# A hybrid decoder layer on eight cores: repeated waits left out, and five places in the order of work changed

### Which function is being tuned?

```python
h = rmsnorm(x, norm_mix_g)
c_val, c_gate, qkv, z, b_in, a_in = split(h @ w_in)                    # 3080 columns
glu = c_val * sigmoid(c_gate)
conf = silu(layernorm(causal_dwconv(glu, 31 taps)))                    # over 512 channels
q, k, v = split(silu(causal_dwconv(qkv, 4 taps)));  q, k = l2norm(q), l2norm(k)
beta = sigmoid(b_in);  g = -exp(a_log) * softplus(a_in + dt_bias)
o, S = gated_delta_chunked(q, k, v, g, beta, S0)     # decay = exp(gc_i - gc_j), a triangular solve per chunk
x = x + concat(conf, rmsnorm(o) * silu(z)) @ w_out
gate, val = split(causal_dwconv(rmsnorm(x) @ w_up, 3 taps))
x = x + (silu(gate) * val) @ w_down
x = x + (p @ w_ple) * sigmoid(x @ w_ple_gate)
y = rmsnorm(x, norm_final_g)                         # and the last rows of each convolution and S as new states
```

### What was edited?

- `Passed` wraps each engine's `wait_ge` and leaves out a wait for a semaphore value that the same engine has already waited for or passed. All waits of all five programs go through it (the many lines that differ by the name alone are left out below).
- On TensorE, waits for drained banks and for the convolutions' head rows are put in the middle of the projection ahead (`kc` 2 to 5), ahead of the convolution that needs them. The down product's first pass waits, group of weights by group, for the gated rows of that group alone. The semaphore `dgf` becomes a fifth count of `uhead`. On ScalarE and VectorE some pairs of waits change places.
- The banks of LayerNorm's mean and square are let go at piece 4 instead of 3.
- The second pass of the conformer convolution in the block of five tiles goes from behind projection 6 to behind 9, 10 and 11.
- From block 1 on, the first tile's decay and its exponential go from behind projections 10 and 11 to behind 8 and 9, where LayerNorm's logarithm is. In block 0 they stay.
- The norm of the fifth row tile of the last block goes from between the down products to behind the gate products (`ple`).
- The result rows (`fin`) of blocks 0 to 2 come one tile later, the last two behind the first two output products of the next block.

```diff
@@ projections @@
     conv = {g: [("cconv", b, 0, g)] for g in range(4)} if b else {}
     if b and passes(b) > 1:
-        conv[6] = [("cconv", b, 1, g) for g in range(4)]
+        conv.update({9: [("cconv", b, 1, 0)], 10: [("cconv", b, 1, 1)], 11: [("cconv", b, 1, 2), ("cconv", b, 1, 3)]})
...
-        if c in (10, 11):
-            yield ("decay" if c == 10 else "dexp", b, tile_order(b)[0])
+        if c in ((8, 9) if b else (10, 11)):
+            yield ("dexp" if c % 8 == (1 if b else 3) else "decay", b, tile_order(b)[0])
@@ ffn_units @@
+def late_fin(b):
+
+    return 2 if b < LASTB else 1
...
     late = []
+    fifth = extra[-4:] if b + 2 <= LASTB and sum(BLOCKS[b + 2]) % 2 else []
+    extra = extra[:len(extra) - len(fifth)]
...
-        out.append((40, [("ple", b, t, 0)]))
+        out.append((40, [("ple", b, t, 0)] + (fifth[t] if t < len(fifth) else [])))
     out.append((40, [("ple", b, 0, 1)]))
     for t in range(1, nt):
-        out.append((40, [("finsq", b, t - 1), ("finrstd", b, t - 1), ("ple", b, t, 1), ("fin", b, t - 1)]))
-    out.append((0, [("finsq", b, nt - 1), ("finrstd", b, nt - 1), ("fin", b, nt - 1)]))
+        out.append((40, [("finsq", b, t - 1), ("finrstd", b, t - 1), ("ple", b, t, 1)] + [("fin", b, t - late_fin(b))] * (t >= late_fin(b))))
+    out.append((0, [("finsq", b, nt - 1), ("finrstd", b, nt - 1)] + [("fin", b, nt - 1)] * (late_fin(b) == 1)))
@@ schedule @@
         order = norm_order_last(nt) if b == LASTB else norm_order(nt)
+        fins = [("fin", b - 1, t) for t in range(sum(BLOCKS[b - 1]) - 2, sum(BLOCKS[b - 1]))] if b else []
         for step in order[:nt]:
             for kind, t in step:
                 yield ("wout", b, t) if kind == "wout" else (kind, b, t, "ffn")
+            if fins:
+                yield fins.pop(0)
@@ @@
+class Passed:
+
+
+    def __init__(self, engine):
+        self.engine = engine
+        self.value = {}
+
+    def wait_ge(self, s, v):
+
+        if v > self.value.get(id(s), 0):
+            self.value[id(s)] = v
+            self.engine.wait_ge(s, v)
@@ pe_program @@
     def pe_program(pe):
+        pe_at = Passed(pe)
...
             banks.take(key, readers, ring)
-            wait_bank(*key)
+            pe_at.wait_ge(*bank_ready(*key))
...
                         ins = pe.matmul(o[:, 0:c1 - c0], lhsT=w[:, kc, (c % 4) * 128:(c % 4 + 1) * 128], rhs=hta(c0, c1)[:, kc, :], start=kc == 0, stop=kc == 7)
+                        if r == 0 and c in (4, 8, 12) and 2 <= kc < 5:
+                            pe_at.wait_ge(*drained("qkv", b, c - 6 + kc, last_range(b)))
+                        if r == 0 and c in (4, 8, 12) and kc == 5:
+                            pe_at.wait_ge(*done("qhead", b, c - 1))
+                        if r == 0 and c == 0 and b and 2 <= kc < 5:
+                            pe_at.wait_ge(*drained("gluv", b, kc - 2, last_range(b)))
+                        if r == 0 and c == 0 and b and kc == 5:
+                            pe_at.wait_ge(*done("cbp_head", b))
...
             elif kind == "qconv":
...
-                for c in cs:
-                    pe.wait_ge(*done("qhead", b, c))
+                pe_at.wait_ge(*done("qhead", b, cs[-1]))
...
-            elif kind == "ln" and u[2] == 3:
+            elif kind == "ln" and u[2] == 4:
                 for name in ("lnm", "lnq"):
                     banks.held.discard(banks.of[(name, b, u[3])][0])
...
                         ins = pe.matmul(o[:, 0:c1 - c0], lhsT=wbuf(("wu", b, i))[:, kc, q * 128:(q + 1) * 128], rhs=htf(c0, c1)[:, kc, :], start=kc == 0, stop=kc == 7)
+                        if r == 0 and q == 3 and kc == 4:
+                            pe_at.wait_ge(*done("uhead", b, i, 4))
+                        if r == 0 and q == 0 and i and kc in (2, 4):
+                            pe_at.wait_ge(*drained("up", b, i - 1, kc // 2, last_range(b)))
...
             elif kind == "fconv":
...
-                pe.wait_ge(*done("dgf", b, i))
-                for q in range(4):
-                    pe.wait_ge(*done("uhead", b, i, q))
+                pe_at.wait_ge(*done("uhead", b, i, 4))
...
             elif kind == "down":
                 h, g, t = u[2], u[3], u[4]
                 k0, nk = ((0, 8), (8, 8), (16, 6))[g]
-                if h == 0 and g == 0 and t == 0:
-                    for i in range(11):
+                if h == 0 and t == 0:
+                    for i in range(k0 // 2, (k0 + nk) // 2):
                         for r in range(len(rngs(b))):
-                            pe.wait_ge(*drained("fconv", b, i, 2, r))
-                            pe.wait_ge(*drained("fconv", b, i, 3, r))
+                            pe_at.wait_ge(*drained("fconv", b, i, 2, r))
+                            pe_at.wait_ge(*drained("fconv", b, i, 3, r))
@@ act_program @@
             elif kind == "lvl":
                 t, lvl = u[2], u[3]
-                if lvl >= 3:
-                    act.wait_ge(*filled("rup", b, t, lvl - 3) if lvl > 3 else filled("lT", b, t, lvl))
+                if lvl > 3:
+                    act_at.wait_ge(*filled("rup", b, t, lvl - 3))
```

More of the change, by code:

```diff
@@ L881, in pe_program @@
                 if lvl == 1:
-                    pe.wait_ge(*drained("at", b, t))
+                    pe_at.wait_ge(*drained("at", b, t))
                 else:
-                    pe.wait_ge(*drained("lT", b, t, lvl - 1))
-                    pe.wait_ge(*drained("lP", b, t, lvl - 1))
+                    pe_at.wait_ge(*drained("lT", b, t, lvl - 1))
+                    pe_at.wait_ge(*drained("lP", b, t, lvl - 1))
                 for h in range(4):
@@ L918, in pe_program @@
                 TT = Rm[0]
-                pe.wait_ge(*drained("rup", b, t, levels(b, t)))
-                pe.wait_ge(*drained("tmv", b, t))
-                pe.wait_ge(*done("kbe", b, t))
+                pe_at.wait_ge(*drained("rup", b, t, levels(b, t)))
+                pe_at.wait_ge(*drained("tmv", b, t))
+                pe_at.wait_ge(*done("kbe", b, t))
                 o = take("u", b, t, ring=ring_of("delta", b))
@@ L931, in pe_program @@
                 t = u[2]
-                pe.wait_ge(*drained("w", b, t))
-                pe.wait_ge(*done("S_bf", *((b, t - 1) if t else (b - 1, BLOCKS[b - 1][0] - 1) if b and BLOCKS[b - 1][0] else (0, -1))))
+                pe_at.wait_ge(*drained("w", b, t))
+                pe_at.wait_ge(*done("S_bf", *((b, t - 1) if t else (b - 1, BLOCKS[b - 1][0] - 1) if b and BLOCKS[b - 1][0] else (0, -1))))
                 o = take("v", b, t, ring=ring_of("delta", b))
@@ L962, in pe_program @@
                 ov = take("v", b, t, h)
-                pe.wait_ge(*done("S0b_lo", h))
-                pe.wait_ge(*done("S0b_hi", h))
-                pe.wait_ge(*done("wTx", h))
+                pe_at.wait_ge(*done("S0b_lo", h))
+                pe_at.wait_ge(*done("S0b_hi", h))
+                pe_at.wait_ge(*done("wTx", h))
                 for s in range(16):
@@ L990, in pe_program @@
                 if t == 0:
-                    pe.wait_ge(*mixed(b))
-                pe.wait_ge(*drained("ot", b, t))
+                    pe_at.wait_ge(*mixed(b))
+                pe_at.wait_ge(*drained("ot", b, t))
                 for h in range(2):
@@ L1087, in act_program @@
     def act_program(act):
+        act_at = Passed(act)
         sig_readers = []
@@ L1226, in act_program @@
                 t = u[2]
-                act.wait_ge(*filled("dB", b, t))
-                act.wait_ge(*done("cf_ngc", b))
+                act_at.wait_ge(*filled("dB", b, t))
+                act_at.wait_ge(*done("cf_ngc", b))
                 if inverse_before(b, t):
-                    act.wait_ge(*drained("kk", *inverse_before(b, t)))
+                    act_at.wait_ge(*drained("kk", *inverse_before(b, t)))
                 for h in range(4):
@@ L1324, in act_program @@
                 t = u[2]
-                act.wait_ge(*done("xple", b, t, 1))
-                act.wait_ge(*junk_users[-1])
+                act_at.wait_ge(*done("xple", b, t, 1))
+                act_at.wait_ge(*junk_users[-1])
                 junk_users.append(done("fss", b, t))
@@ L1330, in dve_program @@
     def dve_program(dve):
+        dve_at = Passed(dve)
         hb_reader = [None, None]
@@ L1334, in hb_free @@
             if hb_reader[i]:
-                dve.wait_ge(*hb_reader[i])
+                dve_at.wait_ge(*hb_reader[i])
         for u in schedule():
@@ L1353, in dve_program @@
                 t, w = u[2], u[3]
-                dve.wait_ge(*drained("down", b, 1, t))
+                dve_at.wait_ge(*drained("down", b, 1, t))
                 hb_free(t % 2)
@@ L1401, in dve_program @@
                     if c >= SLOTS:
-                        dve.wait_ge(*qconv_done(b, c - SLOTS))
-                        dve.wait_ge(*done("qsave", b, c - SLOTS))
+                        dve_at.wait_ge(*qconv_done(b, c - SLOTS))
+                        dve_at.wait_ge(*done("qsave", b, c - SLOTS))
                     elif b:
```

(14 more changed lines are left out.)

586 lines of the change are left out of this document (293 added, 293 removed).

### Where does the old version spend its time?

One profiled execution on the slowest core, in us unless ns is written; L12 is line 12 of the kernel. 1 busy time (PEld: TensorE's weight loads), 2 busy tenths in 40 slices (PEclk: granted clock), 3 DMA queues, 4 the chain that ended last, 5 costly groups with the idle time before them and its releaser, 6 DMA issues.

```text
span 1532.5 us, 40308 instructions; the slowest of 8 cores (1520.8 to 1532.5 us)
## 1 busy us (share of the span) xinstructions
PE 1198.0 (78%) x14318; PEld 654.6 (43%) x14318; DVE 736.8 (48%) x1362; ACT 566.3 (37%) x1127; POOL 367.6 (24%) x872
## 2 busy tenths in 40 slices
PE   3786434977988888876998959766898898799896
PEld 1344333433444444433444535533454443455442
DVE  3433667423556455243665536232666556343225
ACT  2452232245445233354444133336455323233104
POOL 3521432113334211104233102003333211212000
PEclk9886766997999999978999979977999999899998
DMA  7842126532545596524564866213444388455461
GB/s 146 154 80 48 59 110 147 98 61 51 97 94 93 117 181 164 95 39 75 99 112 104 160 149 143 54 30 63 84 84 84 63 153 208 72 105 100 75 120 69
DMA packets 31342, 154.80 MB, mean 101 GB/s; under 512 B 3888, under 2 KB 9008, under 8 KB 17328
## 3 DMA queue, kind: packets, MB, share of 16 engines
q0 software_dynamic: 18720, 113.94, 42.6%
q1 hardware_dynamic: 12432, 38.30, 7.4%
HBM read 251.33 MB, written 15.55 MB: 174 GB/s over the span
## 4 chain that ended last, share of the span: by engine, by line
PE 64%; issue 13%; ACT 9%; DVE 8%; POOL 2%; DMA 2%; DVEq 0%; ACTq 0%; POOLq 0%; SPq 0%
PE pb L1014 19%; PE pb L1053 10%; PE pb L732 8%; PE pb L1001 4%; PE pb L818 3%; PE pb L1036 3%; PE pb L1079 2%; PE pb L717 2%; PE pb L721 2%; PE pb L706 1%; PE pb L841 1%; PE pb L887 1%; PE pb L906 1%; ACT sig L1309 1%; PE pb L753 1%
## 5 line engine op out<-in xcount | busy, mean ns | idle before, releaser
L1014 PE MATMUL pb<-hTf,wr 128*128 128x512 bf16 x1408 | 336.4, 386 | 6.1 <-issue 3.2
L1014 PEld LDWEIGHTS pb<-hTf,wr 128*128 128x128 bf16 x1408 | 132.5, 99 | 153.9 <-issue 26.2
L1053 PE MATMUL pb<-wr,uniA 128*128 128x512 bf16 x704 | 166.5, 389 | 12.8 <-DVE uniA L1686 7.9
L732 PE MATMUL pb<-hTa,wr 128*128 128x512 bf16 x512 | 146.9, 443 | 23.5 <-ACT sig L1209 16.5
L1053 PEld LDWEIGHTS pb<-wr,uniA 128*128 128x128 bf16 x704 | 68.0, 100 | 89.5 <-issue 20.5
L1255 ACT ACTIVATE PTm<-pb 128x512 bf16<-128x512 f32 x98 | 58.4, 596 | 106.1 <-PE pb L887 106.0
L732 PEld LDWEIGHTS pb<-hTa,wr 128*128 128x128 bf16 x512 | 53.4, 111 | 99.5 <-issue 64.9
L1686 DVE SCALAR_TENSOR_TENSOR uniA<-pb,consts_sb,sig 128x512 bf16<-128x512 f32 x88 | 62.0, 746 | 65.2 <-ACT sig L1309 65.2
L706 PE MATMUL pb<-ident_b,hb 128*128 128x128 bf16 x408 | 36.5, 243 | 60.3 <-DVE hb L1363 49.3
L1548 DVE CAST Pm<-pb 128x512 bf16<-128x512 f32 x81 | 55.5, 686 | 50.7 <-PE pb L892 50.7
L1739 POOL DMA_DIRECT2D wr<-w_up x44 | 26.2, 596 | 223.2 <-PE pb L1014 158.0
(11 more groups left out here) (350 smaller groups left out, 2201.3 us busy)
## 6 DMA issues: line engine op xcount, KB each, us to landing
wr<-w_up POOLq DMA_DIRECT2D x44, 1024.0 KB, 8.7
wr<-w_in POOLq DMA_DIRECT2D x24, 1024.0 KB, 9.5
wr<-w_down POOLq DMA_DIRECT2D x16, 1024.0 KB, 9.1
wr<-w_pg POOLq DMA_DIRECT2D x8, 1024.0 KB, 10.1
y_p<-uniC SPq DMA_DIRECT2D x16, 512.0 KB, 3.1
uniC<-x_p SPq DMA_DIRECT2D x13, 512.0 KB, 7.6
uniA<-x_p SPq DMA_DIRECT2D x13, 512.0 KB, 19.4
wr<-w_down POOLq DMA_DIRECT2D x8, 768.0 KB, 8.1
```

Of the source, the lines that this page charges most:

```text
L732: ins = pe.matmul(o[:, 0:c1 - c0], lhsT=w[:, kc, (c % 4) * 128:(c % 4 + 1) * 128], rhs=hta(c0, c1)[:, kc, :], start=kc == 0, stop=kc == 7)
L1014: ins = pe.matmul(o[:, 0:c1 - c0], lhsT=wbuf(("wu", b, i))[:, kc, q * 128:(q + 1) * 128], rhs=htf(c0, c1)[:, kc, :], start=kc == 0, stop=k ...
L1053: ins = pe.matmul(bank("down", b, h, t), lhsT=act_rows(t * 128, t * 128 + 128)[:, k0 + kk, :], rhs=wbuf(("wd", b, h, g))[:, kk, :], start= ...
```

### How long did it take before?

| | |
|---|---|
| time, median of 3 runs | 1533.6 us (1532.16 to 1535.95) |
| profiled execution's own time | 1533.59 us |
| span of the profiled core (slowest of 8) | 1532.5 us (cores 1520.8 to 1532.5) |
| TensorE matmuls busy | 1198.0 us, 78% |
| VectorE / ScalarE / GpSimd busy | 736.8 / 566.3 / 367.6 us |
| chain that ended last | PE 64%, issue 13%, ACT 9%, DVE 8% |
| mean granted TensorE clock of the cores | 0.902 to 0.908 of full speed |

### What happened to the run time?

Faster: a run takes 5.2% less time than it did.

The kernel after takes 1453.3 us (median of 4 runs, 1451.9 to 1454.9) against 1532.9 us before: ratio 0.948, 95% interval 0.946 to 0.950, or 80 us less, where 24 were forecast. The time lies outside the range of 1491 to 1528.

What follows compares the result with a forecast made beforehand. TensorE was taken to bound the kernel, busy 1198.0 of 1532.5 us. Gains of 7 + 9 + 5 + 8 + 3 + 1 = 33 us, less some 9 for other engines' waits, gave 1510 us, range 1491 to 1528.

Steps and rivals of the forecast that it cites:

- The moved fifth norm: Last block's fifth row tile norm, moved behind the gate products: together with the result rows, perhaps 1 us gained.
- moved result rows: Result rows issued later: together with the fifth norm, perhaps 1 us gained.
- The hold of the LayerNorm banks: Banks reserved one piece longer, so the next projection needn't wait for ScalarE's mean copy: 8 of 16.5 us gained.
- the earlier decay: First decay beside the logarithm takes ScalarE work from the projections' end, where TensorE waits 11.6 us: 3 us gained.
- Waits ahead of the down products: Down products no longer wait for the last gated rows: 9 us gained of 7.9 and 2.59 us together.
- The FFN convolutions: Waits between matmul groups there, dropped if passed or moved into mid-projection: 7 of 17.7 us gained.
- The second convolution pass: Last block's conformer convolution, stopping three times for about 2.4 us; spread between projections, 5 us gained.
- The deduction of 9 us: Other engines' waits that end last once TensorE's stops go: some 9 us taken off the summed gain.

### Why was the prediction wrong?

The main cause: the stalls of TensorE fell by 79.7 us (393.3 to 313.6, mean of the cores, from the intervals between weight loads over 0.42 us). 70 us of that is time in which it stood, 10 us is 512-column matmuls that no longer ran at the lower of its two clock levels (45.3 us before, 35.7 after). 34 us of the gain came from fewer and better placed wait instructions (with the waits' change alone the ratio was 0.978), 46 from the order of work and the turn of the banks: put back one at a time in the new kernel, the fifth norm cost 10 us, LayerNorm's short hold 17, and decay and convolution pass together 14. I forecast 24 us less. The direction was right and most of what I named was there, but every large term of the sum was too small, the fifth norm was put at next to nothing without a reason, and one mechanism, the turn of the ring of banks, was not seen. Two more errors worked the same way: I deducted 9 us for waits that would end last then, and I priced stops by their length alone, while a stretch at half the clock often followed them.

- **The moved fifth norm was put at under 1 us; it is 10.** This is a failed reading. I put it with the moved result rows at "perhaps 1". It is the norm of the fifth row tile of the last block; with it alone put back between the down products the changed kernel took 1463.4 us. In the kernel before, the load of its rows was issued at 879.37 us, after nearly all down products, and took 11.2 us; the list of TensorE's waits had one of 12.8 us for this norm. With the norm put back the stage of the down products took 64.0 us instead of 48.9, and the one behind it 25.2 instead of 29.1. I never asked which of the norms' waits the change would move.
- **The turn of the bank ring was not seen: 13 to 17 us.** PSUM's banks are dealt out in turn. Holding two of them for a piece longer does more than spare the next unit a wait. It shifts who gets which bank from there on. Before, the output products of blocks 1 and 3 took the bank of the very last gate product and stood 4.4 and 4.7 us until ScalarE had read it; with the matmuls at half the clock behind, it was 6.2 us each. With nothing changed in the old kernel but that bank, it took 1515.7 us, 17 us less, 12.9 of them these stalls. In the changed kernel the shift in blocks 1 and 2 comes from the hold: with the hold undone it took 1468.8 us, and their stalls were back, but not block 3's. This gain and that of the hold, next, are one gain in part and do not add.
- **The hold of the LayerNorm banks, put at 8 us, is worth 17, but mostly not where I looked.** I expected it at the projection that waits for ScalarE's copy of the mean. But in blocks 2 and 3 the earlier decay stands ahead of that projection, takes a LayerNorm bank first when the hold is undone, and does the waiting. So the hold undone left the projections as they were; it cost 7.4 us at output products and 6.9 us at the decays of blocks 2 and 3.
- **Waits ahead of the down products, put at 9 us, were 17.3.** Waiting for the gated rows group by group, and not again for what was passed, left 0.1. My sum added a row of three waits, 7.9 us, to the 2.59 us that stood last before the fourth. But the whole of that fourth wait was 4.8 us:

```profile
PE pb L1053 <- issue: 4.8, 1, 4.8
```

  (L1053 is the down product of the kernel before.) The four waits are 12.7 us, and 4.4 us more are first matmuls at half the clock behind them, so that each of the four stalls was 3.4 to 6.3 us. With repeated waits kept but the grouping in place 5.8 us of stall remained, so two thirds of this is the grouping: the first products need the first four of the eleven convolutions, not the last.
- **The FFN convolutions, put at 7 of 17.7 us, gave nearly all.** Their issue waits fell from 17.7 to 0.6 us and their stalls from 27.5 to 7.4. I feared that other waits would end last then. This happened in the last block alone: its period stayed at 10.6 us (10.7 before), since the next up product (L1043) now waits for ScalarE (L1341) behind the convolution (L1067), as in the chain of the changed kernel below.

```profile
1277.75 0.86 PE pb L1067 x45
...
1278.70 0.70 ACT sig L1341
1279.39 0.35 issue
1279.74 6.90 PE pb L1043 x49
```

- **The second convolution pass (5 us) and the earlier decay (3 us) were put at 8 us together and are 14.** With both put back the kernel took 1467.9 us. The decay gives about 3 us in each of blocks 1 and 2 (2.8 and 3.5 by stage), which I had put for all three; block 3 gives 9.2 with both. The stalls of the convolutions there fell by 5.4 us against the old kernel, but by 2.9 (7.0 to 4.1) against the run with both put back; what either gave in that block was not taken apart. ScalarE has six table loads fewer with the decay in its new place (65 to 59); that its part comes from them is argued. The page "ScalarE activation tables: per-element evaluation and per-set limits" of the Trainium skill (in "What a function is on this engine") puts two functions of different sets one table load of 1283 ns apart, and two of one set need no switch; the traces agree, with 1283 ns for a load.
- **The moved result rows are worth next to nothing**, as forecast: the stage of the gate products ahead of block 1's output product took 25.2 us in the old kernel with only that product's bank changed, and 25.5 us in the changed kernel.
- **The deduction of 9 us for waits that would end last then was not needed.** What came back was 4 us at the gate products beside the fifth norm, 8 us at the first two decays of blocks 1 to 3, which come earlier and wait for ScalarE's copies of q/k/v rows (7.1 to 14.7 us of stalls), and 2.5 at the conformer convolutions. But all of these are inside the terms above as the runs give them.
- **The price of a wait could not be multiplied.** 0.057 us each times the 1172 wait instructions that TensorE lost would be 67 us; with every repeated wait kept the kernel lost only 13 us. With the repeats kept, down products stalled for 5.8 us and FFN convolutions for 20.3, against 0.1 and 7.4 without, and all other units together stalled some 6 us less. So what a wait costs depends on where it stands; eight of them showed as 0.45 us between two runs of 48 short matmuls.

Put back singly, the parts sum to 41 us beside the 34 of the waits, of 80. The 5 us left were not taken apart, and are about what the intervals of the ratios leave open; result rows and what two parts do only together may be in them.

### What carries over to other kernels?

Where buffers are dealt out in turn, list for every consumer on the critical path which unit used its buffer last; a change of one hold, or one buffer more anywhere, moves all of these, and here the turn alone was worth 13 to 17 us. Ask of each long wait at which moment its load may be issued, not only how long it takes. Put waits by the part that a product needs, and behind long work rather than between short pieces: that gave more than leaving the repeated ones out (some 21 and 13 us here). When a stop is priced, look at the granted clock of the stretch behind it too. And a leave-one-out run can mislead where two remedies cover one wait: look at which unit stands in it.

### What did the runs show of the hardware?

- TensorE stops for 1.0 to 7.4 us in the middle of long series of small matmuls, without a wait that the profile shows. In the kernel before, the second pass of the conformer convolution (L818) had three such stops, 128 weight loads apart (not every matmul has its record in this chain):

```profile
997.38 1.47 PE pb L818 x121
998.85 2.55 issue
1001.40 1.47 PE pb L818 x124
1002.87 2.27 issue
```

  128 loads and their matmuls are 256 instructions, and all traces have it so. Count TensorE's instructions on each core from the first (weight loads, matmuls, waits), and take the intervals of over 1 us between two weight loads of the same q/k/v, conformer or FFN convolution. There are 908 of them on the eight cores of the eight kernels, and every one stands 187 or 188 instructions behind a multiple of 256. In the kernel before, 126 of the 475 such places within a convolution have a stop, and none of the 56678 other places. In the changed kernel these stops are 27.5 of the 31.5 us that its conformer convolutions stall.

  The Trainium skill's page "Runtime: NRT & Kernel Launch" (section "Instruction fetch mechanics") says that an engine's instructions are refilled in blocks of 256 and that the cost of crossing a block is mostly hidden. The distance agrees with the block. The cost is hidden at about three of four such places; at the others over 1 us stands in the open. That the stops are the refill is the near reading; no run was made for it.
- With fewer wait instructions these stops grew. In block 0's convolutions the stalls are 11.8 to 12.3 us in the three kernels with the repeated waits and 16.3 to 17.6 in the five without; the kernel after has a single stop of 4.6 us there. Its short convolution of q/k/v (L782) has one of the same kind:

```profile
66.68 1.99 PE pb L782 x97
68.67 4.28 issue
72.95 0.40 PE pb L782 x20
```

  The convolutions of block 0 alone lost 4 to 5 us by this. Why they grew was not tried.
- Block 0 of the kernel before and of the one with only the output products' banks changed has the same instructions, and its projections took 236.8 and 232.8 us (means of the cores). So a difference of 4 us in one stage between two kernels can be nothing, and 4 of the 17 us of that run may be this.
